# Pieces of the compression halves and of the first and last left unit at the ends of the decode passes

### What does this kernel compute?

```python
def compress_rows(rows, pos_emb, w1, w2):
    ...
    blk = rows[:, idx] + pos_emb[None, None, :, None, :]
    blk = jnp.swapaxes(blk, 2, 3).reshape(B, nc, NSA_KV_HEADS, CMP_BLOCK * HEAD_DIM)
    return jax.nn.gelu(blk @ w1) @ w2

def nsa_attend(q, qpos, gates, k_cmp, v_cmp, k_rows, v_rows, k_win, v_win, kwin_pos):
    ...
    p_c = masked_softmax(s_c, (cmp_end[None, :] <= qpos[:, None])[None, :, None, None, :])
    o_c = jnp.einsum("bqkgc,bckd->bqkgd", p_c.astype(v_cmp.dtype), v_cmp)
    ...
    imp = jnp.einsum("bqkgc,cn->bqkn", p_c, overlap)
    ...
    o = gates[..., 0:1] * o_c + gates[..., 1:2] * o_s + gates[..., 2:3] * o_w
    return o.reshape(B, QB, NSA_WIDTH)

    # in merge_and_ffn
    x = x + jnp.concatenate([o_nsa, c], -1) @ w_out
```

### What does the change do?

In pass 0 the fourth half is issued in pieces of 3, 9 and 4 products, the last of them at the end of the pass. In pass 1 the third half is issued in pieces of 11, 3 and 2. In pass 2 four of the eight products of the first left unit are issued, two after the keys' product and two at the end, with the wait for their weights ahead of them; pass 3 issues the rest. In pass 3 the second left unit is begun earlier, and the last one is issued in pieces of 4, 2 and 2. VectorE and ScalarE do the GELU of the two halves concerned, and VectorE the last left addition, after the pass's output.

```diff
--- before.py
+++ after.py
@@ -879,6 +879,8 @@
                                      ksT[e].rearrange("p (g t s) -> p t g s", g=16, t=16)[:, 4 * n:4 * n + 4], start=True, stop=True)
                     ins.then_inc(sh["slc_made"], 1)
                     pe.wait_ge(*count(f"win_in{p % 2}", 128))
+                    if p == 1:
+                        pe.wait_ge(sh["cmp_in"], 16 * l + 10)
                     pe.wait_ge(sh["kct_kept"], NJOB * l + 2 * p + 3)
                     for e in range(2):
                         ins = mm(ob[e][:, 6, :], q[e], KwT[p % 2][e], start=True, stop=True)
@@ -892,17 +894,22 @@
                     ins.then_inc(sh["small_made"], 1)
                     more = p + 1 < NPR
 
-                    def half(i):
+                    def half(i, js=range(16)):
                         job, b, n, c, bank = HALVES[p][i]
                         earlier = [h for h in late if h[0] * 2 + h[2] < job * 2 + n and h[4] == bank]
-                        hidden(l, job, b, n, bank=bank, taken=2 * earlier[-1][0] + earlier[-1][2] + 1 if earlier else 6)
+                        hidden(l, job, b, n, js=js, bank=bank, taken=2 * earlier[-1][0] + earlier[-1][2] + 1 if earlier else 6)
+
+                    def first_left(k0, K):
+                        half_unit(WR[:, 0], 4, 0, rhs=catT, k0=k0, K=K)
 
                     if more:
                         half(0)
                     else:
                         pe.wait_ge(*count("conv_done", 3))
-                        pe.wait_ge(*count("wr_in0", 16))
-                        half_unit(WR[:, 0], 4, 0, rhs=catT, K=KD - 1)
+                        first_left(4, KD - 1)
+                        pe.wait_ge(*count("wr_in1", 16))
+                        pe.wait_ge(sh["w_masked"], (l + 1) * NPR)
+                        half_unit(WR[:, 1], 7, 0, rhs=catT, K=KD - 1)
                     pe.wait_ge(*count("pc_ready"))
                     mm(ps[0:NCS, 5, 256:384], S[:, 2576:2576 + NCS], grp[:, :], start=True, stop=True).then_inc(sh["pct_made"], 1)
                     pe.wait_ge(*count("w_exped"))
@@ -911,17 +918,17 @@
                     mm(ps[:, 5, 384:384 + NCAND], PcT[0:NCS, :], ov[0:NCS, :], start=True, stop=True).then_inc(sh["imp_made"], 1)
                     if more:
                         half(1)
-                        half(2)
+                        half(2, range(11) if p == 1 else range(16))
                     else:
                         pe.wait_ge(*count("conv_done"))
-                        for n, bank in enumerate((4, 7, 6, 5)):
-                            if n:
-                                pe.wait_ge(*count(f"wr_in{n}", 16))
-                            if bank == 6:
+                        for n, bank in enumerate((4, 7, 6)):
+                            if n == 2:
+                                pe.wait_ge(*count("wr_in2", 16))
                                 pe.wait_ge(*count("stw_kept"))
-                            if bank == 5:
-                                pe.wait_ge(sh["imp_kept"], (l + 1) * NPR)
-                            half_unit(WR[:, n], bank, 0, rhs=catT, k0=0 if n else KD - 1).then_inc(sh["left_made"], 1)
+                            half_unit(WR[:, n], bank, 0, rhs=catT, k0=0 if n == 2 else KD - 1).then_inc(sh["left_made"], 1)
+                        pe.wait_ge(*count("wr_in3", 16))
+                        pe.wait_ge(sh["imp_kept"], (l + 1) * NPR)
+                        half_unit(WR[:, 3], 5, 0, rhs=catT, K=4)
                     pe.wait_ge(*count("s_exped"))
                     for n in range(4):
                         turn(range(4 * n, 4 * n + 4), n).then_inc(sh["st_made"], 1)
@@ -932,12 +939,21 @@
                         pe.wait_ge(*count("stw_kept"))
                         ca, cb = JOBS[p][0][1], JOBS[p][1][1]
                         keys_second(l, 2 * p + 3, NCS, sample_pick, CG[ca])
+                        if p == 0:
+                            half(3, range(3))
+                        elif p == 1:
+                            half(2, range(11, 14))
+                        else:
+                            pe.wait_ge(*count("wr_in0", 16))
+                            pe.wait_ge(sh["cmp_in"], 16 * (l + 1))
+                            first_left(0, 2)
                         pe.wait_ge(*count("st_kept", 3))
                         values_second(l, 2 * p + 3, 2, CG[ca])
-                        if len(HALVES[p]) == 4:
-                            half(3)
+                        if p == 0:
+                            half(3, range(3, 12))
                         pe.wait_ge(*count("st_kept", 2))
                     else:
+                        half_unit(WR[:, 3], 5, 0, rhs=catT, k0=4, K=6)
                         pe.wait_ge(*count("st_kept", 5))
                     pe.wait_ge(*count("vs_in", 32))
 
@@ -960,6 +976,14 @@
                     if more:
                         values_second(l, 2 * p + 4, 3, CG[cb])
                         keys_T(NCS)
+                        if p == 0:
+                            half(3, range(12, 16))
+                        elif p == 1:
+                            half(2, range(14, 16))
+                        else:
+                            first_left(2, 4)
+                    else:
+                        half_unit(WR[:, 3], 5, 0, rhs=catT, k0=6).then_inc(sh["left_made"], 1)
                     pe.wait_ge(*count("o_ready"))
                     tr(ps[0:HD, 1, 0:P], osb, ident[:, :]).then_inc(sh["ot_made"], 1)
                 pe.wait_ge(sh["s_kept"], (l + 1) * NPR)
@@ -1353,7 +1377,8 @@
                     act.activation(S[:, 0:2056], S[:, 0:2056], ACT.Exp, bias=st[:, 14:15], scale=SCALE, accum_out=st[:, 16:17]).then_inc(sh["s_exped"], 1)
                     if more:
                         tanhed(tanh[1], NCS)
-                        tanhed(tanh[2], NCS)
+                        if p != 1:
+                            tanhed(tanh[2], NCS)
                     for n in range(4):
                         act.wait_ge(*count("st_made"))
                         copy(PTS[n // 3][:, 4 * n % 12:4 * n % 12 + 4, :], ps[:, n, :].rearrange("p (k n) -> p k n", n=P)).then_inc(sh["st_kept"], 1)
@@ -1367,8 +1392,6 @@
                         values_kept(NCS, Vc[ba % 4], 2)
                         keys_kept(NCS, KcT[ba % 4])
                         keys_squared(NCS)
-                        if len(tanh) == 4:
-                            tanhed(tanh[3], NCS)
                         values_kept(NCS, Vc[bb % 4], 3)
                         keys_kept(NCS, KcT[bb % 4])
                     act.wait_ge(*count("ot_made"))
@@ -1377,6 +1400,8 @@
                         ins = copy(catT[hp, 0:G, SEQ + 2 * p * DS:SEQ + 2 * (p + 1) * DS].rearrange("p g (e i) -> p e g i", e=2),
                                    ps[0:HD, 1, 0:P].rearrange("p (e h g i) -> p e h g i", e=2, h=2, g=G)[:, :, h])
                     ins.then_inc(sh["s_kept"], 1)
+                    if p < 2:
+                        tanhed(tanh[3 - p], NCS)
                 act.wait_ge(*count("conv_done"))
 
             def expand(l):
@@ -1834,9 +1859,11 @@
                     if more:
                         gelu_out(*halves_of[0])
                         gelu_in(*halves_of[1], banks_of[1])
-                        gelu_in(*halves_of[2], banks_of[2])
+                        if p != 1:
+                            gelu_in(*halves_of[2], banks_of[2])
                         gelu_out(*halves_of[1])
-                        gelu_out(*halves_of[2])
+                        if p != 1:
+                            gelu_out(*halves_of[2])
                         key_means(NCS)
                     else:
                         for n, bank in ((0, 4), (1, 7)):
@@ -1848,20 +1875,21 @@
                     step(tt(s[:, 16:18], s[:, 16:18], GR[:, p * 3 + 1:p * 3 + 3], ALU.mult))
                     if more:
                         key_norm(NCS)
-                        if len(halves_of) == 4:
-                            gelu_in(*halves_of[3], banks_of[3])
                         key_means(NCS)
                         key_norm(NCS)
-                        if len(halves_of) == 4:
-                            gelu_out(*halves_of[3])
                     else:
-                        for n, bank in ((2, 6), (3, 5)):
-                            dve.wait_ge(*count("left_made"))
-                            add_half(n, bank, 0)
+                        dve.wait_ge(*count("left_made"))
+                        add_half(2, 6, 0)
                     dve.wait_ge(*count("pv_done"))
                     step(ts(osb, ps[:, 0, 0:HD], s[:, 16:17], None, ALU.mult))
                     step(stt(osb, ps[:, 0, HD:2 * HD], s[:, 17:18], osb, ALU.mult, ALU.add))
                     stt(osb, ps[:, 0, 2 * HD:3 * HD], GR[:, p * 3:p * 3 + 1], osb, ALU.mult, ALU.add).then_inc(sh["o_ready"], 1)
+                    if p < 2:
+                        gelu_in(*halves_of[3 - p], banks_of[3 - p])
```

(4 more changed lines are left out.)

### What does the profiler show before the change?

The page is one execution under the profiler, slowest core; times in us unless marked ns, Lnnn a source line. Parts: engine busy times, 40 slices in busy tenths (PEclk is TensorE's granted clock), DMA queues, the critical chain, the costliest instruction groups (busy, mean ns, idle before and its releaser), DMA issues.

```text
span 1933.0 us, 26792 instructions
## 1 busy us (share of the span) xinstructions
PE 1867.3 (97%) x10170; PEld 1424.2 (74%) x10170; DVE 1248.9 (65%) x2631; ACT 369.1 (19%) x957; POOL 119.5 (6%) x219
## 2 busy tenths in 40 slices
PE   7999989999999999999999998999999999999999
PEld 5767666776777777777777676677677777777777
DVE  4899896543376767683358998954436676666631
ACT  2013374222111010000000134842221000010000
POOL 1011300000000000000000114000100000000000
PEclk9999999998999999999999999999999999999999
DMA  6302563662312222122133034046621112121211
GB/s 265 117 19 76 150 216 117 197 212 76 108 47 85 81 73 87 44 109 117 62 113 125 1 112 140 6 149 200 219 99 66 66 66 87 66 87 64 113 60 49
DMA packets 110850, 200.26 MB, mean 104 GB/s; under 512 B 13793, under 2 KB 81650, under 8 KB 105730
## 3 DMA queue, kind: packets, MB, share of 16 engines
q1 hardware_dynamic: 104482, 167.01, 25.5%
q0 software_dynamic: 5568, 30.39, 4.5%
q10 hardware_dynamic: 672, 1.16, 0.2%
HBM read 190.82 MB, written 15.94 MB: 107 GB/s over the span
## 4 chain that ended last, share of the span: by engine, by line
PE 77%; DVE 17%; issue 2%; ACT 2%; SPq 1%; DMA 1%; POOL 0%; DVEq 0%
PE ps L993 29%; PE ps L1058 14%; PE ps L740 9%; PE ps L604 8%; DVE catT L1539 6%; PE ps L591 5%; PE ps L878 2%; PE ps L800 1%; PE ps L831 1%; PE ps L946 1%; SPq L345 1%; PE ps L569 1%; DVE rC L1545 1%; DVE catT L1546 1%; PE ps L683 1%
## 5 line engine op out<-in xcount | busy, mean ns | idle before, releaser
L1539 DVE SCALAR_TENSOR_TENSOR catT<-XC,par,catT 128x512 f32<-128x512 f32 x240 | 180.3, 751 | 7.5
L2031 DVE TENSOR_TENSOR xT<-xT,ps 128x288 f32<-128x288 f32 (+3 forms) x55 | 41.7, 758 | 153.2 <-PE ps L1058 152.9
L993 PE MATMUL ps<-catT,rD 128*128 128x288 f32 x528 | 131.6, 406 | 0.0
L740 PE MATMUL ps<-WR,rD 128*128 128x254 f32 (+1 forms) x512 | 117.3, 384 | 5.1 <-DMA WR<-in_kvc 4.9
L993 PEld LDWEIGHTS ps<-catT,rD 128*128 128x128 f32 x528 | 100.3, 190 | 27.7
L993 PE MATMUL ps<-catT,XC 128*128 128x288 f32 x480 | 119.8, 406 | 0.4 <-DVE rD L1945 0.4
L993 PE MATMUL ps<-rA,WR 128*128 128x288 f32 x448 | 117.8, 406 | 0.0
L1407 ACT ACTIVATE rD<-rD 128x592 f32<-128x592 f32 x44 | 30.7, 697 | 450.2 <-DVE rD L1973 450.2
L740 PEld LDWEIGHTS ps<-WR,rD 128*128 128x128 f32 x512 | 95.8, 189 | 24.9 <-DMA WR<-in_kvc 5.9
L993 PEld LDWEIGHTS ps<-catT,XC 128*128 128x128 f32 x480 | 91.0, 190 | 26.2 <-issue 1.2
L993 PEld LDWEIGHTS ps<-rA,WR 128*128 128x128 f32 x448 | 85.1, 190 | 23.5
(11 more groups left out here) (372 smaller groups left out, 3342.7 us busy)
## 6 DMA issues: line engine op xcount, KB each, us to landing
WR<-in_w_up SPq DMA_DIRECT2D x56, 512.0 KB, 3.6
WR<-in_kvc SPq DMA_DIRECT2D x128, 128.0 KB
rB<-in_ksT SPq DMA_DIRECT2D x256, 64.0 KB, 1.9
rB<-in_w_up SPq DMA_DIRECT2D x32, 512.0 KB, 4.3
rD<-in_kvc SPq DMA_DIRECT2D x96, 128.0 KB
rD<-in_w_down SPq DMA_DIRECT2D x8, 1408.0 KB, 7.8
rB<-in_w_down SPq DMA_DIRECT2D x6, 1408.0 KB, 6.6
WR<-in_w_glu SPq DMA_DIRECT2D x16, 512.0 KB, 3.5
```

What stands on the lines that cost most here:

```text
L740: ins = mm(out[:, 0:2 * nb].rearrange("p (c h) -> p c h", h=2), w1[n][:, j, :], chunks[:, j // NPAIR:j // NPAIR + nb, o:o + 2], start=j == ...
L993: ins = mm(ps[:, bank, 0:HN], w[:, k, :], h[:, k, :], start=k == 0, stop=k == 3)
L1539: ins = stt(yc[:, 0:SEQ], xc[:, k:k + SEQ], w, yc[:, 0:SEQ], ALU.mult, ALU.add)
L2031: step(tt(x, x, src, ALU.add))
```

### What were the times without the change?

| what | value |
|---|---|
| median of 3 runs | 1936.38 us |
| lowest and highest run | 1927.58 and 1937.73 us |
| the profiled execution's own time | 1934.74 us |
| its span | 1933.0 us |
| TensorE busy | 1867.3 us (97%) |
| VectorE busy | 1248.9 us (65%) |
| ScalarE busy | 369.1 us (19%) |
| mean granted TensorE clock | 0.99 |

### What was predicted before the run?

TensorE, busy 97% of the span, was taken to bound the decode passes. Gains in passes 0, 1 and 3 against the weights' stall summed to about -1 us for both layers, plus 1 us for clock: 1936 us, range 1925 to 1944.

### What happened to the run time?

Slower: a run takes 0.52% more time than it did.

The changed kernel takes 1941.31 us (median of 7 runs, 1937.02 to 1944.28), the kernel before 1930.89 us (median of 7, 1927.58 to 1937.86). The ratio is 1.0052, with a 95% interval from 1.0037 to 1.0068: slower by about 10 us. The 1936.38 us in the table of before is the median of three of these seven runs.

The account below looks back on a forecast made before the run.

Parts of the forecast that it names:

- the main case: Whole kernel: time stays within 0.5% of the kernel before, at 1936 us; chance 0.62.
- Pass 3: End of pass 3: filling the gaps of 1.05 us before the transpose and 0.89 us before the weighing gains about 1.9 us.
- The transfers: SyncE's queue behind pass 0's fourth half: the buffer is refetched later, so everything up to the output weights slides about 4.5 us.
- the stall: Pass 2, after its first keys' product: TensorE waits for output weights, about 7 us in the second layer, 6 in the first.
- 1 to 1.7: Start of pass 3: 1 to 1.7 us later than before, moved work taken out, after the stall eats earlier gains.
- The gains of passes 0 and 1: Ends of passes 0 and 1: pieces moved into TensorE's gaps give back about 1.75 and 1.8 us.
- The clock: Both layers: filled gaps may lift the first layer's clock, the stall may lower the second's; 1 us added.

### Why was the prediction wrong?

The forecast was no change, 1936 us, within a range of 1925 to 1944 us. The measured 1941.31 us lies inside the range, but the kernel became slower by 0.52% (interval 0.37 to 0.68), where the main case said that it stays. That the time lies in the range is luck: the forecast stood on 1936.38 us, the median of three runs of the kernel before, and seven runs put that kernel at 1930.89 us. The same slowdown on top of 1936.38 us would have been 1946 us.

**Pass 3 was read the wrong way round; this is the step that failed.** The prediction let pass 3 gain about 1.9 us a layer, from two gaps of 0.89 and 1.05 us at its end, and counted the products put there as free: it had no term for what they had covered. The gaps did close. But the products came out of the row that kept TensorE busy while VectorE chose the blocks and ScalarE took the exponential. That chain takes 11.3 us from the importances on; the row in front of the transposes shrank from 12.37 to 7.04 us, and the transposes waited 4.49 us in each layer and then ran in 4.31 and 3.96 us instead of 2.24, part of the time at 1.2 GHz (the granted clock was 0.56 behind the wait in the second layer). On equal work pass 3 lost 4.7 us in the second layer. With this part of the change put alone into the kernel before, the kernel took 1938.54 us, a ratio of 1.0044 (1.0026 to 1.0061). The row before the change had just about 1 us to spare, and both numbers could be read from the trace of before. In the words of the Trainium skill (TensorE: Matmul & The Clock Gate, section "Step-by-step: what each phase is for"), "The MATMULs themselves stay in program order". The trace agrees: the pieces of the last left unit stood behind the waiting transposes, at 1424.69 us, and did not run in the 4.49 us.

**The transfers slid as forecast, but the wait came elsewhere first.** The forecast was that everything SyncE issues behind the fourth half slides by about 4.5 us and that pass 2 stalls about 7 us (6 in the first layer) for the output weights. Within the layer the slide was 4.3 us. The weights' wait was only 2.04 us in the second layer and 4.30 in the first, because TensorE had already waited 4.68 and 1.18 us for the keys of pass 2, which slid too. The two waits together, 6.7 and 5.5 us, come close to the stall that was forecast, but the prediction did not name the first. In the kernel before, 10.6 us lay between the last issue of these keys and the scores that need them. The change ate that from both sides: in the second layer the issue ended 5.5 us later, and the shorter passes 0 and 1 asked for the keys 4.8 us earlier. Behind these two came late landings: the keys had been issued 9 us ahead of GpSimd's gather of the values and landed within 3.7 us of their issue, and now their issue ended 1 us behind the gather's start and the scores started 6.0 us after the last issue began. The Trainium skill (DMA: Bandwidth & Descriptors, section "Queues, rings and completion order") says that a DMA engine takes turns between the queues that have work. A late landing beside a gather fits that, but no run here separates the queues. With the left units issued as in the kernel before, ending the fourth half before the weighing instead of at the end of the pass took the kernel from 1928.9 to 1922.83 us (ratios to the kernel before on the same chip 0.9995 and 0.9958); in the changed kernel the same edit took it from 1941.31 to 1932.69 us (1.0052 and 1.0019).

On equal work pass 3 of the second layer thus began 2.9 us later than before, where 1 to 1.7 had been forecast; the larger miss is pass 3 itself, a loss of 4.7 us where a gain of 1.9 had been forecast.

**The gains of passes 0 and 1 were right in sum.** Forecast were 1.75 and 1.8 us. With the fourth half ended before the weighing and the left units as before, passes 0 and 1 of the second layer took 43.14 and 35.58 us instead of 44.60 and 38.27, gains of 1.5 and 2.7 us, and the kernel was faster than before, 0.9958 (0.9942 to 0.9974).

**The clock** got 1 us in the forecast. In the changed kernel each new wait of 4 to 5 us was followed by slow records: the scores of pass 2 in the second layer took 5.88 us instead of 3.65 behind the keys' wait, the transposes about 1.9 us more behind theirs.

So the slowdown has two main causes, each shown by a pair of kernels that differ in it alone: the lost cover in pass 3 (8.5 us by its ratio, in the kernel before) and the late refill, the buffer freed only at the end of pass 0 (6.1 us by the medians and 7.1 by the ratios, with the left units as before). The moved left units cost more than the cover: with both mended in the changed kernel (the fourth half ended before the weighing, and 22 products again between the importances and the transposes) it was still only at 1929.53 us, against 1922.83 us with the left units wholly as before. The first left unit's wait for its weights in pass 2, 3.23 and 2.45 us there, is part of that; the difference was not split further between pass 2 and pass 3. Against these stand the gains of passes 0 and 1, 8 us by their ratio. The parts do not add up exactly: their sum is a loss of 13 to 14 us, and 10 were measured.

What stays open is how much the cover is worth in company: putting it back gave 5.6 us by the ratios (3.2 by the medians) once the refill was early, and nothing that could be measured in the changed kernel (both ratios 1.0052). Each such difference is uncertain by about 4 us, so part of the spread may be chance. In the profiled execution of the changed kernel with the cover put back, pass 3 did become 4.65 and 2.71 us shorter, and longer waits ahead of it, for the keys (2.2 and 8.3 us) and in the first layer for the weights (5.5 us), took most of that back. In the first layer these waits came before any product that had been moved, which speaks for a difference between executions and not for an effect of the cover; more traces of that kernel would be needed to show it.

### What carries over to other kernels?

Work that fills one gap is taken from another place: before products are moved, compare the row they leave with the chain of the other engines that it covers, here 12.37 us against 11.3 us. A piece that is the last reader of a buffer also carries the refill with it, and every transfer issued behind it in the same queue. What the change gains ahead of such a transfer brings its reader forward as well, so both have to fit into the slack between the issue and the reader, here 10.6 us. A gap of half a microsecond at the end of a pass is cheap beside either.

### What did the hardware show that was not expected?

The 64 KB loads of keys had landed 1.7 to 3.7 us after their issue began when issued ahead of GpSimd's gather. When the row of them ended 1 us behind the gather's start, the scores that need them started 6.0 us after the last issue began; 1.7 us behind it, the longest landing was 5.8 us (the kernel with the left units as before); 2.6 us behind it, the scores started 7.5 us after the last issue began (the kernel with the cover put back). In the last case the issue ended 7.1 us later within the layer than in the kernel before, and 8.3 us were waited.

The low clock did not always set in at once behind a wait, and the length of the wait alone does not say when. Behind the 2.04 us wait for the weights the four records of the first left unit still took 1.24 us, and only the weighing after them fell to a granted clock of 0.50 (2.79 us instead of 1.55). In the kernel with the early fourth half and the cover put back, the same four records took 2.29 us behind a 2.45 us wait, but 1.40 us behind a 3.23 us wait in the first layer, where the weighing after them then took 2.60 us.
